# A two-layer hybrid trunk on one core: Newton steps with an operand in PSUM, weight quarters in another order, one projection tile in another bank, two weight slots awaited in parts

## Chip, cores and metric

The kernel runs on one core of one Trainium2 chip. The metric is the time of one execution on the device, in microseconds (us), as the median of several runs. Engines are called by the names of the profile: PE is TensorE, DVE is VectorE, ACT is ScalarE, POOL is GpSimd, SP is SyncE, whose queue here issues the weight loads.

## What is computed

The input x has 512 tokens of 1024 features; 16 learned meta tokens are put ahead, so there are 528 columns. Layer 0 is one input projection, a diagonal state-space mixer beside stick-breaking attention, and an output projection. Layer 1 is a gated linear recurrence (HGRN2) with its own projections, the last of them `out_c`. Every mixer and every MLP stands inside a residual with a layer norm behind it:

```python
h = layer_norm(ALPHA * h + mix, ln_mix_g[layer], ln_mix_b[layer])
hid = jnp.square(jax.nn.relu(h @ mlp_w_up[layer] + mlp_b_up[layer]))
h = layer_norm(ALPHA * h + hid @ mlp_w_down[layer] + mlp_b_down[layer], ...)

def layer_norm(x, g, b):
    mu = jnp.mean(x, -1); var = jnp.mean(jnp.square(x - mu), -1)
    return (x - mu) * lax.rsqrt(var + LN_EPS) * g + b
```

So there are four layer norms, numbered n = 0 to 3 in the code and called the first to the fourth in the text: behind `out_ab`, `down03`, `out_c` and `down13`. All is float32.

## The kernel before

**Layout.** The residual `h` lies transposed in SBUF: 8 chunks of 128 features by 528 tokens. Each float32 factor of a product is split into a high part that the fast matmul format holds exactly and a low part, the rest; a product is three matmuls (high by high, high by low, low by high). For activations these are `hh` and `hl`, for weights `wh` and `wl`.

**Weights.** All weight matrices come as a stream of slots of 128 x 2048 float32 (1 MB) through a ring of three (`RING`). For each slot SP issues the load into `raw` once PE has finished the slot three back (L632 to L636, semaphore `tile_done`); ACT makes the high part (`high`, L1569); the low part `raw - wh` is made by DVE for the slots in `LOWS_DVE` (L2277) and by POOL for those in `LOWS_POOL` (L695). PE waits for the low part in `arrived` (L857), then runs the slot's tiles. `G + 5` is the second slot of `out_c`. `FIRST_QUARTER` is the fourth slot of the stage `up10` (the first part of the second MLP): ACT and POOL make it in one quarter and then the other three, and PE waits for all of it. The slots of `down10` follow; the first of them gets its low part from DVE inside `hidden` (L2852), between the hidden tiles.

**PSUM.** Tiles alternate between bank pairs; a tile may start when the tile two before has been emptied (`free_bank`, L585). Stages of layer 1 use one bank of a pair of two. For `out_c`, tiles 0 and 1 are computed together, chunk by chunk, as the gated heads arrive (L1534 to L1539), tile 0 in bank 0 and tile 1 in bank 3; the rest of the stage is `run("out_c", ..., first=1)`.

**A layer norm** works in two halves of the tokens (a = 0, 1; 264 columns each in layer 0, 256 in layer 1). PE sums with a matrix of ones: the mean correction goes to bank 6 + a, the mean square to bank 4 + a. ACT squares the mean correction into `total`. DVE subtracts (`variance`, L2797, result in `total`), ACT makes a first guess of the inverse root with a logarithm and an exponential (`guess_inv_sqrt`, L1883, into `tmq`), and DVE does one Newton step in three dependent instructions (`inv_sqrt`, L2739 to L2744): guess squared, times -0.5 and the variance, plus 1.5 and times the guess; the result goes to bank 4 + a. `inv_sqrt` also serves the RMS norm of the recurrence (`finish`, L2954). Then for each of the 8 chunks DVE scales (`scale_`, L2811), ACT makes `hh` (L1940) and the shifted `h` (L1947), and POOL makes `hl` (L759).

**Behind the norm.** For n < 3 PE goes on with the next stage's first four tiles at once (`run_after`, L975): for each half it takes chunk by chunk, the products with `hh` (L988, L989) as soon as the high part is there, those with `hl` (L987) one step later. Then it goes to the third slot of that stage. POOL makes the third slot's low part in four quarters (`low_piece`, L724) that are put between its `hl` instructions by the table `PIECES`, whose keys are (half, chunk) and whose values are the quarters made behind that chunk. After the fourth quarter it adds 4 to `w_lo`, for which PE waits. All engines run their instructions in the order in which they are written.

## Time and profile before

| | us |
|---|---|
| median of 3 runs (1309.13 to 1309.89) | 1309.66 |
| the profiled execution | 1309.33 |
| its span from first to last instruction | 1307.6 |
| PE busy | 1274.3 (97%) |
| DVE busy | 820.3 (63%) |
| ACT busy | 634.3 (49%) |
| POOL busy | 334.7 (26%) |
| mean granted clock of PE | 0.994 of full speed |

The profile comes from one execution. Times in a timeline count from the start of the span. What stands in brackets at the end of a row is how long the engine had been idle before it and who ended that. An arrow reads "output <- inputs", L and a number is the line of the kernel, and x3 is a group of three consecutive instructions with their common time. Ends of matmuls are modelled, so the distance of two starts is more exact than a start and an end. A granted clock of 1.00 is 2.4 GHz, 0.50 is 1.2 GHz.

### The profile page before, as it was taken

Reading aid. Unit: us, or ns where it says so; the run is one execution under the profiler, and the core shown is the slowest. Engines: PE = TensorE matmul, PEld = TensorE weight load, DVE = VectorE, ACT = ScalarE, POOL = GpSimd, SP = SyncE. Lnnn points to the kernel's source line nnn. Section 1 sums busy time; section 2 is a strip of 40 time slices with the busy share of each in tenths; the row PEclk is TensorE's granted clock in tenths of the full one; section 3 lists DMA queues with packets and bytes.
Section 4 is the critical chain, followed back from the end, with each engine's and each line's share of the span. In section 5 each row is a group of like instructions: output and inputs, shape, how many; then the busy total and the mean of one; then the engine's idle time right before and its main releaser. Section 6 shows DMA issues by size and latency. Waiting matters only on the chain.

```text
span 1307.6 us, 23167 instructions
## 1 busy us (share of the span) xinstructions
PE 1274.3 (97%) x9734; PEld 1167.4 (89%) x9734; DVE 820.3 (63%) x1372; ACT 634.3 (49%) x981; POOL 334.7 (26%) x212
## 2 busy tenths in 40 slices
PE   7999999999999999999999999999999999999996
PEld 6999867989999999999898998987888898998984
DVE  6988775566567375483657456366666673745746
ACT  4344487465256154263565345364454472552634
POOL 0101173364200201102655135114651102011040
PEclk9999999999999999999999999999999999999998
DMA  6641200223323323223222222222222332233311
GB/s 192 148 109 35 67 1 1 98 65 97 97 70 125 97 73 122 82 89 119 68 66 65 65 66 70 89 68 78 84 70 92 97 128 95 88 111 97 97 65 65
DMA packets 112152, 111.50 MB, mean 85 GB/s; under 512 B 8144, under 2 KB 109728, under 8 KB 112048
## 3 DMA queue, kind: packets, MB, share of 16 engines
q1 hardware_dynamic: 108528, 106.77, 25.7%
q0 software_dynamic: 3120, 3.15, 1.5%
q8 instruction: 77, 1.26, 0.4%
q14 instruction: 27, 0.22, 0.1%
q10 hardware_dynamic: 400, 0.11, 0.0%
HBM read 107.91 MB, written 2.10 MB: 84 GB/s over the span
## 4 chain that ended last, share of the span: by engine, by line
PE 86%; DVE 5%; issue 3%; ACT 2%; POOL 2%; DMA 1%; POOLq 0%; SPq 0%; DVEq 0%
PE pb L879 47%; PE pb L1091 6%; PE pb L1093 6%; PE pb L1092 6%; PE pb L1052 2%; PE pb L1053 2%; PE pb L1054 2%; POOL hl L759 1%; PE pb L1333 1%; PE pb L1460 1%; PE pb L891 1%; PE pb L1331 1%; PE pb L987 1%; PE pb L1358 1%; PE pb L989 1%
## 5 line engine op out<-in xcount | busy, mean ns | idle before, releaser
L710 POOL TENSOR_TENSOR wl<-raw,wh 128x512 fp32r<-128x512 f32 (+2 forms) x71 | 196.2, 2780 | 682.9 <-ACT wh L1577 672.8
L879 PE MATMUL pb<-hidl,wh 128*128 128x264 f32 (+1 forms) x744 | 197.4, 320 | 0.0
L879 PE MATMUL pb<-hidh,wh 128*128 128x264 f32 (+1 forms) x744 | 197.3, 319 | 0.0
L879 PE MATMUL pb<-hidh,wl 128*128 128x264 f32 (+1 forms) x744 | 197.3, 319 | 0.0
L1577 ACT ACTIVATE wh<-raw 128x2048 fp32r<-128x2048 f32 x71 | 135.4, 1907 | 84.6 <-DMA raw<-in_mlp_w_down 61.6
L879 PE MATMUL pb<-hh,wh 128*128 128x264 f32 (+1 forms) x584 | 150.1, 318 | 2.6 <-POOL wl L710 1.1
L879 PE MATMUL pb<-hh,wl 128*128 128x264 f32 (+1 forms) x584 | 145.0, 310 | 0.0
L879 PE MATMUL pb<-hl,wh 128*128 128x264 f32 (+1 forms) x584 | 144.9, 309 | 0.0
L879 PEld LDWEIGHTS pb<-hidh,wh 128*128 128x128 f32 x744 | 123.6, 188 | 9.6
L879 PEld LDWEIGHTS pb<-hidh,wl 128*128 128x128 f32 x744 | 123.4, 188 | 9.7
L879 PEld LDWEIGHTS pb<-hidl,wh 128*128 128x128 f32 x744 | 123.4, 188 | 9.6
L879 PEld LDWEIGHTS pb<-hh,wh 128*128 128x128 f32 x584 | 95.2, 189 | 12.7 <-issue 3.5
L879 PEld LDWEIGHTS pb<-hl,wh 128*128 128x128 f32 x584 | 95.3, 188 | 6.3 <-issue 1.2
L879 PEld LDWEIGHTS pb<-hh,wl 128*128 128x128 f32 x584 | 95.1, 188 | 5.9
L2641 DVE TENSOR_TENSOR h<-h,pb 128x528 f32<-128x528 f32 (+1 forms) x32 | 22.2, 695 | 98.1 <-PE pb L879 98.1
L2270 DVE TENSOR_TENSOR wl<-raw,wh 128x2048 fp32r<-128x2048 f32 (+1 forms) x32 | 62.0, 1938 | 11.3 <-ACT wh L1577 11.2
L1052 PE MATMUL pb<-wh,hh 128*128 128x256 f32 (+1 forms) x216 | 63.5, 294 | 0.0
L1589 ACT ACTIVATE wh<-raw 128x1024 fp32r<-128x1024 f32 x24 | 25.4, 1057 | 73.4 <-DMA raw<-in_mlp_w_up 73.4
L1053 PE MATMUL pb<-wl,hh 128*128 128x256 f32 (+1 forms) x216 | 60.8, 282 | 0.0
L1054 PE MATMUL pb<-wh,hl 128*128 128x256 f32 (+1 forms) x216 | 60.8, 281 | 0.0
L988 PE MATMUL pb<-hh,wh 128*128 128x264 f32 (+1 forms) x192 | 50.4, 290 | 7.5 <-ACT hh L1940 7.1
L1093 PE MATMUL pb<-hh,wl 128*128 128x264 f32 (+1 forms) x192 | 54.7, 285 | 0.0
(489 smaller groups left out, 3255.6 us busy)
## 6 DMA issues: line engine op xcount, KB each, us to landing
raw<-in_mlp_w_up SPq DMA_DIRECT2D x32, 1024.0 KB, 5.3
raw<-in_mlp_w_down SPq DMA_DIRECT2D x32, 1024.0 KB, 5.1
raw<-in_w_in_c SPq DMA_DIRECT2D x16, 1024.0 KB, 5.3
raw<-in_w_in_ab SPq DMA_DIRECT2D x8, 1024.0 KB, 6.9
raw<-in_w_out_ab SPq DMA_DIRECT2D x4, 1024.0 KB, 5.0
raw<-in_w_out_c SPq DMA_DIRECT2D x4, 1024.0 KB, 5.1
wl<-in_w_in_ab POOLq DMA_DIRECT2D x3, 1024.0 KB, 11.6
x_tok<-in_x SPq DMA_DIRECT2D x2, 1024.0 KB, 8.0
```

The source lines that it names most:

```text
L710: pool.tensor_tensor(wl[:, c % RING, a:b], raw[:, c % RING, a:b], wh[:, c % RING, a:b].bitcast(F32), ALU.subtract).then_inc(w_lo, 4 // (le ...
L879: mm = pe.matmul(pb[:, bank + b, 0:z_ - a], lhs, rhs[:, a:z_], start=first and hi and k == 0, stop=last and k == len(todo) - 1)
L988: pe.matmul(o, lh, xh, start=kc == 0 and not (a and name == "q0"), stop=False, skip_group_check=True)
L1052: pe.matmul(o, hh[:, kc, a:a + rows], wh[:, c % RING, w], start=kc == 0, stop=False)
L1053: pe.matmul(o, hh[:, kc, a:a + rows], wl[:, c % RING, w], start=False, stop=False)
L1054: mm = pe.matmul(o, hl[:, kc, a:a + rows], wh[:, c % RING, w], start=False, stop=kc == KC - 1)
L1091: pe.matmul(o, lh, xh, start=first and kc == 0, stop=False, skip_group_check=True)
L1092: pe.matmul(o, lh, xl, start=False, stop=False, skip_group_check=True)
L1093: mm = pe.matmul(o, ll, xh, start=False, stop=kc == 3, skip_group_check=True)
L1577: act.activation(wh[:, c % RING, :], raw[:, c % RING, :], ACT.Copy).then_inc(w_hi, 1)
L1589: act.activation(high_[:, :, 0:P], wide[:, :, 0:P], ACT.Copy).then_inc(w_hi_a, 1)
L2270: ins = TT(wl[:, c % RING, q], raw[:, c % RING, q], wh[:, c % RING, q].bitcast(F32), ALU.subtract)
```

## The change

1. The layer norms' variance is written to its own PSUM bank (4 + a) in place of `total`. ACT's logarithm reads it there. The three Newton instructions become `inv_sqrt_banked`: variance times -0.5 and the guess, times the guess, plus 1.5 and times the guess, each in place in that bank. `finish` keeps `inv_sqrt`.
2. `PIECES`: of the four quarters of the third slot, the first alone stays behind the last chunk of the first half; the others go behind chunks 1, 4 and 7 of the second half (before: two behind the last chunk of the first half, then behind chunks 2 and 4).
3. Tile 2 of `out_c` goes to bank 1 in place of bank 0, and waits for the last `g` tile to be emptied in place of tile 0 of `out_c`. The low part of slot G + 5 is made by DVE in two halves (`low_half`); PE begins the slot after the first (`begun`) and waits for the second ahead of chunk 4.
4. For the fourth slot of `up10` PE waits for the first quarter, and ahead of chunk 2 for the rest.

```diff
--- before.py
+++ after.py
@@ -66,7 +66,7 @@
 QUAD_BANKS = ((4, 5, 6), (7, 2, 3))
 LOW_LN = {STAGES[name][0] + STAGES[name][1] + 2: n for n, name in enumerate(LN_STAGE[:3])}
 HALF_OUT = {0: 0, 2: 4}
-PIECES = {(0, 7): (0, 1), (1, 2): (2,), (1, 4): (3,)}
+PIECES = {(0, 7): (0,), (1, 1): (1,), (1, 4): (2,), (1, 7): (3,)}
 AFTER = {0: [("up00", 0), ("up00", 1), ("up00", 2), ("up00", 3)],
          1: [("f0", 0), ("f0", 1), ("q0", 0), ("q0", 1)],
          2: [("up10", 0), ("up10", 1), ("up10", 2), ("up10", 3)]}
@@ -343,7 +343,7 @@
                 return pb[:, b + 1, :]
             if name in ("glu", "out_ab") and t < 2:
                 return pb[:, b + 4:b + 6, 0:LH]
-            if name == "out_c" and t == 1:
+            if name == "out_c" and t in (1, 2):
                 return pb[:, b + 1, :]
             return pb[:, b, :] if name in TOK else pb[:, b:b + 2, 0:LH]
 
@@ -429,6 +429,7 @@
         mix_hi = sem("mix_hi")
         mix_ready = sem("mix_ready")
         mix_last = sem("mix_last")
+        out_half = sem("out_half")
         hid_ready = sem("hid_ready")
         summed = sem("summed")
         d_summed = sem("d_summed")
@@ -588,6 +589,8 @@
                 if t == 1:
                     return c12_out, 4 * QUADS.index("up" + name[4:]) + 4
                 return emptied(f"down{name[4]}{int(name[5]) - 1}", 6)
+            if name == "out_c" and t == 2:
+                return emptied("g", 7)
             by, n = EMPTIED[STAGES[name][2] + t - 2]
             return emptied_by[by], n
 
@@ -863,13 +866,22 @@
                 else:
                     pe.wait_ge(w_lo, 4 * LOWS_POOL.index(c) + 4)
 
+            def begun(c):
+
+                if c == FIRST_QUARTER:
+                    pe.wait_ge(w_lo, 4 * LOWS_POOL.index(c) + 2)
+                elif c == G + 5:
+                    pe.wait_ge(out_half, 1)
+                else:
+                    arrived(c)
+
             def products(name, t, c, w0, rh, rl, first, last, hi=True, lo=True):
 
                 lh, ll = wh[:, c % RING, w0:w0 + P], wl[:, c % RING, w0:w0 + P]
                 bank = 2 * ((STAGES[name][2] + t) % 2)
                 if name in ("glu", "out_ab") and t < 2:
                     bank += 4
-                if name == "out_c" and t == 1:
+                if name == "out_c" and t in (1, 2):
                     bank += 1
                 todo = [(lh, rh)] if hi else []
                 todo += [(lh, rl)] if lo else []
@@ -897,7 +909,7 @@
                 per = tiles // slots
                 for j in range(first, slots):
                     if not (quarters and j == 0):
-                        arrived(s0 + j)
+                        begun(s0 + j)
                     for k in range(per):
                         t = j * per + k
                         if t < tile:
@@ -914,6 +926,8 @@
                                 pe.wait_ge(*ready_(n))
                             if quarters and t == 0 and n % 2 == 0:
                                 pe.wait_ge(w_first, n // 2 + 1)
+                            if k == 0 and n == {FIRST_QUARTER: 2, G + 5: 4}.get(s0 + j, KC):
+                                arrived(s0 + j)
                             mm = products(name, t, s0 + j, kc * cols_ + k * P, rh[:, kc, :], rl[:, kc, :], n == 0, n == kcs - 1)
                             if between and n < kcs - 1:
                                 between(t, n)
@@ -1921,7 +1935,7 @@
                     act.activation(part(name, total[:, :], a), ln_part(name, 6, a), ACT.Square).then_inc(s1_squared, 1)
 
                 def guess(a):
-                    guess_inv_sqrt(part(name, total[:, :], a), part(name, tmq[:, 0, :], a), var_out, 2 * n + 1 + a)
+                    guess_inv_sqrt(ln_part(name, 4, a), part(name, tmq[:, 0, :], a), var_out, 2 * n + 1 + a)
 
                 for t in range(KC - 1):
                     if t == 4:
@@ -2743,6 +2757,13 @@
                 step(STT(t, t, -0.5, x_, ALU.mult, ALU.mult))
                 step(STT(o, t, 1.5, guess, ALU.add, ALU.mult))
 
+            def inv_sqrt_banked(guess, x_, n):
+
+                dve.wait_ge(guessed, n)
+                step(STT(x_, x_, -0.5, guess, ALU.mult, ALU.mult))
+                step(TT(x_, x_, guess, ALU.mult))
+                step(STT(x_, x_, 1.5, guess, ALU.add, ALU.mult))
+
             def layer_norm(n, scale):
 
                 name = LN_STAGE[n]
@@ -2797,7 +2818,7 @@
                 def variance(a):
                     dve.wait_ge(s1_squared, 2 * n + 1 + a)
                     dve.wait_ge(ln_s2, 2 * n + 1 + a)
-                    STT(part(name, total[:, :], a), ln_part(name, 4, a), LN_EPS, part(name, total[:, :], a), ALU.add,
+                    STT(ln_part(name, 4, a), ln_part(name, 4, a), LN_EPS, part(name, total[:, :], a), ALU.add,
                         ALU.subtract).then_inc(var_out, 1)
 
                 def settle_mean(m, a):
@@ -2805,8 +2826,7 @@
                     me.step(TT(hp, hp, ln_part(name, 6, a), ALU.subtract))
 
                 def root(a):
-                    inv_sqrt(part(name, tmq[:, 0, :], a), part(name, total[:, :], a), part(name, tmq[:, 1, :], a),
-                             ln_part(name, 4, a), 2 * n + 1 + a + (8 if n >= 2 else 0))
+                    inv_sqrt_banked(part(name, tmq[:, 0, :], a), ln_part(name, 4, a), 2 * n + 1 + a + (8 if n >= 2 else 0))
 
                 def scale_(m, a):
                     me.settle()
@@ -2973,6 +2993,13 @@
                 if n >= 2:
                     dve.wait_ge(mix_ready, 4 + n - 1)
                 STT((bc, lf)[n % 2][:, 16:L], on[:, n, 16:L], cols_b[:, 72 + n:73 + n], e, ALU.mult, ALU.mult).then_inc(ho, 1)
+
+            def low_half(k):
+
+                c, q = G + 5, slice(k * SLOT // 2, (k + 1) * SLOT // 2)
+                dve.wait_ge(w_hi, rank(c) + 1)
+                TT(wl[:, c % RING, q], raw[:, c % RING, q], wh[:, c % RING, q].bitcast(F32),
+                   ALU.subtract).then_inc(w_lo_dve if k else out_half, 1)
 
             def out_low(i):
 
@@ -3033,7 +3060,8 @@
                     low(G + 4)
                 if n == 7:
                     out_low(7)
-                    low(G + 5)
+                    low_half(0)
+                    low_half(1)
             layer_norm(2, ALPHA)
             mlp(1)
```

## Rows read from the trace of the kernel before

**Rows 1.** The chain that ended last, whole kernel: its shares by engine
```profile
PE 86%; DVE 5%; issue 3%; ACT 2%; POOL 2%; DMA 1%; POOLq 0%; SPq 0%; DVEq 0%
```

**Rows 2.** What TensorE waited for, whole kernel: total us, times, longest us
```profile
PE pb L988 <- ACT hh L1940: 7.1, 5, 2.6
...
PE pb L987 <- POOL hl L759: 3.3, 3, 1.1
```

**Rows 3.** Timeline of POOL and DVE, first norm: start, us, engine, line, operation
```profile
272.93 4.59 POOL L710 TENSOR_TENSOR wl<-raw,wh 128x2048 fp32r<-128x2048 f32 x1
...
275.02 0.43 DVE L2800 SCALAR_TENSOR_TENSOR total<-pb,total 128x264 f32<-128x264 f32 x1
...
276.40 1.41 DVE L2742 TENSOR_TENSOR tmq<-tmq 128x264 f32<-128x264 f32 x1 [0.27 <-ACT tmq L1888]
277.85 0.43 DVE L2743 SCALAR_TENSOR_TENSOR tmq<-tmq,total 128x264 f32<-128x264 f32 x1
```

**Rows 4.** Line L2742 in norms two, three, four: ns min/median/max, first and last start
```profile
L2742 DVE TENSOR_TENSOR tmq<-tmq x2: 425/912/1399, 641.5 to 653.2; 128x264 f32<-128x264 f32 x2
...
L2742 DVE TENSOR_TENSOR tmq<-tmq x2: 414/1104/1794, 936.1 to 949.6; 128x256 f32<-128x256 f32 x2
...
L2742 DVE TENSOR_TENSOR tmq<-tmq x2: 418/422/426, 1286.6 to 1295.5; 128x256 f32<-128x256 f32 x2
```

**Rows 5.** TensorE's timeline, norms one and three; then stretches with granted clock (third-last column)
```profile
280.05 0.36 PE L988 MATMUL pb<-hh,wh 128*128 128x264 f32 x1 [2.06 <-ACT hh L1940]
...
940.13 0.36 PE L988 MATMUL pb<-hh,wh 128*128 128x256 f32 x1 [2.57 <-ACT hh L1940]
...
942.00:943.00 1.00, 1.00 (x7) 1.00 (x6) 0.93 (x4) 0.91 (x3) 0.63 (x2) 0.50 0.00 0
...
280.05:294.52 14.47, 14.25 (x107) 13.49 (x108) 12.21 (x31) 12.58 (x28) 7.91 (x10) 1.00 0.13 44
...
940.13:956.00 15.87, 15.65 (x108) 14.70 (x108) 12.22 (x31) 12.60 (x29) 7.94 (x10) 0.89 0.08 26
```

**Rows 6.** Timeline of DVE, two dependent instructions in PSUM, third norm
```profile
921.88 0.70 DVE L2782 SCALAR_TENSOR_TENSOR pb<-pb,total 128x512 f32<-128x512 f32 x1
922.61 0.70 DVE L2783 TENSOR_TENSOR pb<-pb,h 128x512 f32<-128x512 f32 x1
```

**Rows 7.** Timeline of POOL, then TensorE, second half of the first norm
```profile
292.61 2.54 POOL L728 TENSOR_TENSOR wl<-raw,wh 128x512 fp32r<-128x512 f32 x2
295.12 2.16 POOL L759 TENSOR_TENSOR hl<-h,hh 128x264 fp32r<-128x264 f32 x3
...
301.44 2.18 POOL L759 TENSOR_TENSOR hl<-h,hh 128x264 fp32r<-128x264 f32 x3 [0.24 <-POOL wl L728]
...
295.90 0.51 PE L987 MATMUL pb<-hl,wh 128*128 128x264 f32 x2 [1.10 <-POOL hl L759]
...
306.58 0.40 PE L879 MATMUL pb<-hh,wh 128*128 128x264 f32 x2
```

**Rows 8.** Timeline of DVE, POOL and TensorE around the third projection tile (out_c)
```profile
898.10 2.28 DVE L2270 TENSOR_TENSOR wl<-raw,wh 128x2048 fp32r<-128x2048 f32 x1
...
899.41 5.44 POOL L710 TENSOR_TENSOR wl<-raw,wh 128x2048 fp32r<-128x2048 f32 x1 [7.13 <-ACT wh L1577]
...
899.51 0.39 PE L879 MATMUL pb<-mh,wl 128*128 128x512 f32 x1
901.19 0.47 PE L879 MATMUL pb<-mh,wh 128*128 128x512 f32 x1 [1.29 <-DVEq L2760]
```

**Rows 9.** Timeline of POOL, TensorE and DVE, last slot of up10 and the next
```profile
974.79 5.18 POOL L710 TENSOR_TENSOR wl<-raw,wh 128x512 fp32r<-128x512 f32 x2 [10.00 <-ACT wh L1574]
...
980.03 0.50 PE L879 MATMUL pb<-hh,wh 128*128 128x512 f32 x1 [1.14 <-POOL wl L710]
...
988.51 2.29 DVE L2270 TENSOR_TENSOR wl<-raw,wh 128x2048 fp32r<-128x2048 f32 x1
...
991.05 0.40 PE L879 MATMUL pb<-hidh,wh 128*128 128x512 f32 x1
```

## Prediction, made before the changed kernel was timed

> **What bounds the kernel now.** I read the shares of the chain that ended last first [rows 1]: TensorE (PE) carries 86% of it, VectorE (DVE) only 5%. An edit outside PE can therefore only pay where PE stands still. The second view is the table of what PE waited for [rows 2]. Two kinds of its rows belong to the layer norms: 7.1 us for the high parts of the normed activations (5 waits, the longest 2.6), and 3.3 us for their low parts (3 waits of 1.1), which GpSimd (POOL) makes. The third view is the order in time around each norm and around two weight slots [rows 3 to 9]. There the reader is to see four things: one DVE multiplication that lasts three to four times as long as its neighbours while POOL is running, a low clock behind the longest wait, a wait right behind two quarters on POOL, and two waits of PE for weights or a bank.
>
> Everything behind these places hangs on PE: weight loads are issued when PE has finished a slot, and evacuations follow its tiles. So what PE gains there is kept to the end, unless another row says otherwise. I look for such rows part by part. Times are those of the profiled execution (1309.33 us outside, span 1307.6); the median of the timed runs is 1309.66, so 0.33 is added at the end.
>
> **Part 1, the Newton step.** In the first norm POOL subtracts a whole weight slot from 272.93 for 4.59 us, to 277.52. The first multiplication of the root (L2742, both inputs in SBUF) starts at 276.40 and lasts 1.41 us; the next one, also all in SBUF, lasts 0.43 once POOL is done [rows 3]. In the other norms the same L2742 lasts 0.41 to 0.43 in one half, where POOL is idle [rows 4]. Its end here, 277.81, is 0.29 behind POOL's end: it stood until POOL was through. L2800, which has one input in PSUM, started at 275.02 in the middle of the same POOL instruction and lasted 0.43 us. So an input in PSUM takes the instruction out of POOL's way. After the change all three steps of the root have one. What goes: 1.41-0.43 = 0.98 in the first norm [rows 3], 1.399-0.425 = 0.97 in the second, 1.794-0.414 = 1.38 in the third, nothing in the fourth (418 to 426 ns in both halves) [rows 4]. The second halves' roots are not stalled and nothing changes there. Sum 3.33 us, and all of it is on the path: PE stands with no work when the root is late (2.06 us before the first product of the norm's first half, 2.57 in the third norm [rows 5]), and more of that idle is left than is taken away. What is late next is the same chain, DVE's first scaling, then ScalarE's (ACT) high part, only earlier. PE's own preparation was over when the wait began, and POOL's slot, which the second slot's products need, is over too (277.52 against a first product at 280.05-0.98 = 279.07).
>
> What the new operands cost: no row shows this very form (PSUM in and out in place, 256 or 264 wide). Two neighbours bound it. By duration, one PSUM input is free: 0.43 [rows 3]. By the distance in a dependent pair, a PSUM result read again from PSUM starts its successor 0.73 after itself at a length of 0.70, that is 0.03 later [rows 6]; the SBUF pair at 276.40 and 277.85 has 0.04. I take 0, and keep 0.1 us for each of five roots (four first halves, and the last one of the fourth norm, where DVE has no idle left) as the upper end: 0 to +0.5; a gain of 0.02 each is the lower end. The variance and ACT's logarithm change the memory of their operand in the same way and fall under the same bound.
>
> The Trainium skill, "VectorE: DVE Perf Modes", in its section on the TRN2 errata, gives a larger fixed cycle count for a VectorE instruction that reads PSUM than for one that reads SBUF (120 against 58 at 0.96 GHz). By it, two more PSUM reads in each of five roots would cost an estimated 0.65 us and the total would be 0.6 higher. The rows of this case do not show such a difference, so the sum goes by them.
>
> **What part 1 does to the clock.** Behind the 2.57 us wait of the third norm the granted clock is 0.50 in the microsecond from 942, so 1.2 GHz; behind the 2.06 us of the first norm it stays at 1.00 [rows 5]. The same 108 matmuls (107 in the first norm's record) take 15.87 us in one and 14.47 in the other [rows 5]: 1.4 us lost. With the root 1.38 earlier the third norm's wait is 2.57-1.38 = 1.19 us, shorter than the two that left the clock alone. I take the 1.4 us as won; the other end is 0.
>
> **Part 2, the quarters spread.** Before, POOL makes quarters 0 and 1 of the third slot (2.54 us, so 1.27 each) after the last low part of the first half, then three low parts of the second half from 295.12, 0.72 each. PE waits 1.10 us for the first one [rows 7]. It was ready at 295.90-1.10 = 294.80. With one quarter only ahead of it, that low part is there at 295.12+0.72-1.27 = 294.57: the wait goes whole. The second follows 0.72 later. Quarter 1 then stands ahead of the third low part, which comes when it came before, 295.12+2.16 = 297.28. PE runs 88 matmuls from 295.90 to 306.58, 0.12 us each, and asks for the third part 22 matmuls behind the first, at 298.6; 1.10 earlier is 297.5: 0.2 in hand, the tightest place. Quarter 2 now stands behind two more low parts and quarter 3 behind the last, so those low parts come earlier than before. The work of POOL is the same, so what ended at 301.44+2.18 = 303.62 with a low part now ends there with quarter 3. The slot is wanted at 306.58-1.10 = 305.48: 1.9 us in hand. Three norms at 1.10, 1.13 and 1.07 make 3.3 us [rows 2, 7]. Lower end: 0.3 us a norm lost where the 0.2 fails, so 2.4 in all.
>
> **Part 3, third projection tile and the slot in halves.** PE's last product of the first pair of tiles starts at 899.51 and the next comes at 901.19; at 0.23 us a product it could come at 899.74, so 1.45 us are open (the profile counts 1.29 as idle) [rows 8]. Two things hold it: the low part of slot G+5 (DVE, 898.10 for 2.28, to 900.38), and then the evacuation of tile 0, whose bank tile 2 wanted (named as the releaser). The new bank was emptied by the last gate tile long before. The first half of the low part is ready about 1.14 to 1.25 us after 898.10, so by 899.35 at the latest, ahead of 899.74. The second half ends where the whole did, about 900.4 to 900.5, and PE asks for it 12 products later, at 902.5. Gain 1.45 (ends: 1.29 and 1.45). The tile after it wants the bank of tile 1 at 905.2, and DVE empties that tile right behind the one that released PE at 901.19. One place is tight: POOL starts its own slot subtraction at 899.41 and stood until DVE was through (5.44 us instead of 4.6) [rows 8]. DVE's second half starts at about 899.25, 0.16 before that.
>
> **Part 4, slot up10+3 in two waits.** PE starts this slot at 980.03; it could at 978.74, 1.29 us earlier. POOL's two instructions run from 974.79 to 979.97, the first quarter done by 976.1; PE would use the rest six products later, at 980.1, just when it is there [rows 9]. But 48 products later, at 991.05, PE goes to the next slot, and its low part is made by DVE from 988.51 for 2.29, to 990.80. DVE reaches it without a pause, late because POOL held it up at 974.8 to 980, and this change does not move that. PE would come at 989.76 and wait until about 990.9. Of 1.29 won, 0.15 is left: the wait moves from one slot to the next. I count 0.15 (ends 0 and 1.29).
>
> **Sum.** 3.33 + 1.4 + 3.3 + 1.45 + 0.15 = 9.6 us. 1309.33 - 9.6 = 1299.7, and with 0.33 for the median 1300.0.
>
> **The rivals.**
> - *The clock still falls in the third norm.* For it: the clock is granted by activity, and the shift moves every pause in time. Against: the new pause is under half the one that made it fall. 1300.0 + 1.4 = 1301.4.
> - *POOL gets in between DVE's two halves of G+5.* POOL's 4.6 us from 899.41 would end at 904.0, DVE's second half at 905.2, and PE, which wants it at 902.5, would wait 2.7 us. 1302.7, both with the clock 1304.1. Against: 0.16 us of lead, with both engines' start hanging on ACT. In the Trainium skill, "SBUF — State Buffer", in the list under the engine and DMA doors, the SBUF port pair that VectorE and GpSimd share is held for one whole instruction by whoever starts first; by it, two halves give POOL a chance that one instruction did not, and the rows on POOL's 5.44 us agree that the later one stands still.
> - *Part 4 pays in full,* because the slot behind it isn't what PE waits for: 1298.9. Against: the DVE row at 988.51.
> - *Slower: the third slot's last quarter comes too late for PE.* It is now the last thing that POOL does. Its place is the end of each run after a norm, its margin 1.9 us. If the 12 POOL instructions of the second half were each held up by DVE as the one at 899.41 was (0.84 us), the quarter would come 10.1 late and cost 8.2 a norm, 24.6 in three, against 9.6: 1324.6. It decides for slower from 5.1 us of lateness a norm on. Against: all DVE instructions there read PSUM, and none of the POOL rows is stretched.
> - *The operand in PSUM doesn't free the instruction* (POOL holds it all the same): parts 1 and clock give nothing, 1304.7. Against: L2800.
>
> **Chances.** Forecast, its details within 0.8: 0.62. Clock still falls 0.11; POOL between the halves 0.07; part 4 in full 0.08; PSUM doesn't free 0.04; other small losses that land between 1301 and 1307 0.04; slower rival 0.02; within the noise 0.02. The range 1298.6 to 1302.8 leaves out the last four, and some of the tails. A difference under 0.2% (2.6 us) can't be told from none here; every case but the last two is beyond it: faster 0.96, same 0.02, slower 0.02.
>
> **What would show it right or wrong.** Right: the root's first step at 0.43 us in all norms while POOL runs; PE's wait for the high part down to about 1.1, 1.1 and 1.2 us; granted clock 1.00 right through the third norm; no wait for POOL's low parts in the norms; no wait of PE before the third projection tile; PE's wait at up10+3 gone, and a new one of about 1.1 us for DVE's low part of the slot behind it. Wrong: a root step still over 1 us, a clock of 0.5 near 935, a DVE subtraction of the second half over 2 us, or a wait at the third slot behind a norm.

## The result, and the profile after

The changed kernel takes 1299.1 us (median of 4 runs, 1298.77 to 1299.32), the kernel before 1309.8 beside it (4 runs, 1309.13 to 1312.67): ratio 0.9914, 95% interval 0.9897 to 0.9931. The profiled execution took 1298.77 us outside, span 1297.0. The forecast was 1300.0 (1298.6 to 1302.8); the gain is 10.7 us where 9.6 was expected. Two later executions of the kernel before, of 1395 and 1779 us at a mean granted clock of 0.85 and 0.66, are left out of every time below.

First the chain that ended last, by engine, of the changed kernel; it answers to [rows 1]:

```profile
PE 89%; DVE 7%; ACT 3%; issue 1%; DMA 0%; DVEq 0%; SPq 0%
```

TensorE's share is up from 86%, and POOL is out of the chain. Then two rows of what TensorE waited for (total us, times, longest), answering to [rows 2]:

```profile
PE pb L1002 <- ACT hh L1954: 3.7, 5, 1.2
PE pb L891 <- DVE wl L2284: 1.6, 2, 0.9
```

The waits for the high parts went from 7.1 to 3.7 us, the longest from 2.6 to 1.2. The row for POOL's low parts (3.3 us) is gone. Of the two waits in the second row, 0.9 is the one behind up10+3, and the other (0.65 at 44.43) was there before (0.67 at 44.70). Now the timelines (start, us, engine, line, operation, in brackets the idle time before), in the order of the prediction's parts. The root in the first norm beside POOL's slot, and its first step in the third norm, where POOL's instruction runs from 926.74 to 931.32, answering to [rows 3, 4]:

```profile
272.60 4.58 POOL L713 TENSOR_TENSOR wl<-raw,wh 128x2048 fp32r<-128x2048 f32 x1
...
276.05 0.44 DVE L2763 SCALAR_TENSOR_TENSOR pb<-pb,tmq 128x264 f32<-128x264 f32 x1 [0.25 <-ACT tmq L1902]
276.53 0.44 DVE L2764 TENSOR_TENSOR pb<-pb,tmq 128x264 f32<-128x264 f32 x1
277.00 0.44 DVE L2765 SCALAR_TENSOR_TENSOR pb<-pb,tmq 128x264 f32<-128x264 f32 x1
...
929.78 0.43 DVE L2763 SCALAR_TENSOR_TENSOR pb<-pb,tmq 128x256 f32<-128x256 f32 x1 [0.25 <-ACT tmq L1902]
```

No step of the root is longer than 0.44 us, though POOL's instruction (272.60 to 277.18) covers the first two from end to end. From one step's start to the next are 0.48 and 0.47 us; before, the two steps in SBUF that were not held up started at 277.85 and 278.31, 0.46 apart. TensorE, first products and first low-part products, answering to [rows 5, 7]:

```profile
278.74 0.36 PE L1002 MATMUL pb<-hh,wh 128*128 128x264 f32 x1 [1.07 <-ACT hh L1954]
...
293.35 0.39 PE L1001 MATMUL pb<-hl,wh 128*128 128x264 f32 x1
...
641.64 0.36 PE L1002 MATMUL pb<-hh,wh 128*128 128x264 f32 x1 [1.06 <-ACT hh L1954]
...
932.43 0.36 PE L1002 MATMUL pb<-hh,wh 128*128 128x256 f32 x1 [1.19 <-ACT hh L1954]
```

The wait before the second half's low part (1.10 in rows 7) is away, and the norms' waits are 1.07, 1.06 and 1.19. Of the third norm, the stretch around its first product (us, busy time of PE, PEld, DVE, ACT, POOL, granted clock, DMA share, GB/s); the clock is 1.00, where 942 to 943 had 0.50:

```profile
931.00:941.00 10.00, 8.68 (x67) 8.15 (x66) 7.80 (x21) 7.24 (x16) 4.02 (x6) 1.00 0.33 105
```

The third projection tile and the slots of up10 and down10, answering to [rows 8, 9]:

```profile
893.33 2.35 DVE L3001 TENSOR_TENSOR wl<-raw,wh 128x1024 fp32r<-128x1024 f32 x2
...
894.64 5.55 POOL L713 TENSOR_TENSOR wl<-raw,wh 128x2048 fp32r<-128x2048 f32 x1 [7.13 <-ACT wh L1591]
...
894.96 0.39 PE L891 MATMUL pb<-mh,wh 128*128 128x512 f32 x1
...
964.22 5.24 POOL L713 TENSOR_TENSOR wl<-raw,wh 128x512 fp32r<-128x512 f32 x2 [8.84 <-ACT wh L1588]
...
977.98 2.28 DVE L2284 TENSOR_TENSOR wl<-raw,wh 128x2048 fp32r<-128x2048 f32 x1
...
980.32 0.50 PE L891 MATMUL pb<-hidh,wh 128*128 128x512 f32 x1 [0.90 <-DVE wl L2284]
```

The product at 894.96 comes 0.23 us behind its neighbour, without a wait; the wait at up10+3 (1.14) is gone and one of 0.90 stands at the next slot, for the DVE row above it.

How far ahead of its old time each landmark lies gives the gain by place. It takes only start times, not the modelled ends. "First low part" is TensorE's first product with a low part of the norm's second half, at which POOL's wait stood:

| landmark | before | after | ahead by | gained since the last |
|---|---|---|---|---|
| DVE, last addition ahead of norm 1 | 272.43 | 272.11 | 0.32 | 0.32 (no part of the change lies ahead of it) |
| first product, norm 1 | 280.05 | 278.74 | 1.31 | 0.99 |
| first low part, second half | 295.90 | 293.35 | 2.55 | 1.24 |
| first product, norm 2 | 645.12 | 641.64 | 3.48 | 0.93 |
| first low part, second half | 660.90 | 656.13 | 4.77 | 1.29 |
| third projection tile | 901.19 | 894.96 | 6.23 | 1.46 |
| first product, norm 3 | 940.13 | 932.43 | 7.70 | 1.47 |
| first low part, second half | 957.17 | 946.79 | 10.38 | 2.68 (1.4 of it the clock) |
| first product of down10 | 991.05 | 980.32 | 10.73 | 0.35 |

Two yardsticks for these differences: between the fourteen profiles of this case the first row alone lies anywhere from 272.11 to 272.98, so a total of one profile against another is uncertain by several tenths; and from the first product of down10 to the end all of them take 316.5 to 316.7 us.

### The profile page after: what moved, and what is told of

It is laid out like the page before. It is cut to its first block, busy times and chain, and to the rows that moved or that the text cites. A ratio compares the mean times of both kernels' runs of the same rounds, so it can differ in the third digit from the quotient of the medians.

```text
span 1297.0 us, 23167 instructions
## 1 busy us (share of the span) xinstructions
PE 1273.0 (98%) x9734; PEld 1166.1 (90%) x9734; DVE 816.5 (63%) x1373; ACT 633.6 (49%) x981; POOL 334.7 (26%) x212
## 4 chain that ended last, share of the span: by engine, by line
PE 89%; DVE 7%; ACT 3%; issue 1%; DMA 0%; DVEq 0%; SPq 0%
PE pb L891 48%; PE pb L1105 6%; PE pb L1107 6%; PE pb L1106 6%; PE pb L1066 2%; PE pb L1067 2%; PE pb L1068 2%; PE pb L1002 1%; PE pb L1001 1%; PE pb L1003 1%; PE pb L1347 1%; PE pb L1474 1%; PE pb L903 1%; PE pb L1345 1%; PE pb L1372 1%
## 5 line engine op out<-in xcount | busy, mean ns | idle before, releaser
L891 PE MATMUL pb<-hh,wh 128*128 128x264 f32 (+1 forms) x584 | 149.7, 318 | 2.1 <-DVE wl L2249 0.7
L891 PE MATMUL pb<-hl,wh 128*128 128x264 f32 (+1 forms) x584 | 144.6, 309 | 0.0
L2284 DVE TENSOR_TENSOR wl<-raw,wh 128x2048 fp32r<-128x2048 f32 (+1 forms) x31 | 59.7, 1927 | 11.2 <-ACT wh L1591 11.2
L1106 PE MATMUL pb<-hl,wh 128*128 128x264 f32 (+1 forms) x192 | 54.5, 284 | 0.0
```

What stands on the lines that cost most here:

```text
L891: mm = pe.matmul(pb[:, bank + b, 0:z_ - a], lhs, rhs[:, a:z_], start=first and hi and k == 0, stop=last and k == len(todo) - 1)
L1106: pe.matmul(o, lh, xl, start=False, stop=False, skip_group_check=True)
L2284: ins = TT(wl[:, c % RING, q], raw[:, c % RING, q], wh[:, c % RING, q].bitcast(F32), ALU.subtract)
```

## The experiments

"Before" was timed again beside each group: medians 1310.4 (23 runs), 1310.6 (27), 1310.7 (9) and 1310.4 (15). These 74 runs lie between 1308.6 and 1314.9, so on the whole above the first sets. That spread became a question of its own; x1 and x5 are about it.

**p1_newton: part 1 alone.**

```diff
+            def inv_sqrt_banked(guess, x_, n):   # x_ is the norm's PSUM part
+                step(STT(x_, x_, -0.5, guess, ALU.mult, ALU.mult))
+                step(TT(x_, x_, guess, ALU.mult))
+                step(STT(x_, x_, 1.5, guess, ALU.add, ALU.mult))
```

> Only part 1 (the Newton step in PSUM) on the kernel before. Theory: the stall behind POOL goes in three norms (0.98 + 0.97 + 1.4 us) and with the shorter pause of the third norm its low clock (1.4): 4.6 to 4.9 us faster, about 1305.0; the root's first step 0.43 us in all halves, granted clock 1.00 right through the third norm. Rival, the operand in PSUM does not free the instruction: 0 and the step still at 1.4 to 1.8 us. Rival, the clock falls by its own phase: 3.4 us and 0.5 still in the third norm.

Measured: 1303.86 (1303.48 to 1303.93), ratio 0.9947 (0.9935 to 0.996). The three steps of the first norm are 0.44 us each beside POOL, the waits for the high parts fall to 3.6 us with the longest 1.1, and the clock stays at 1.00 in all three norms. It is worth 6.5 us against the median of before, where 4.6 to 4.9 were expected, and 5.4 profiled run against profiled run. The second is 3.4 of stall, 1.4 of clock and some 0.6 more, of which about 0.35 lies between the third projection tile and the third norm's first product (37.22 us where before has 38.94, against a stall of 1.37); its cause is open. The first holds more clock than that one fall.

**p2_pieces: part 2 alone.**

```diff
-PIECES = {(0, 7): (0, 1), (1, 2): (2,), (1, 4): (3,)}
+PIECES = {(0, 7): (0,), (1, 1): (1,), (1, 4): (2,), (1, 7): (3,)}
```

> Only part 2 (the quarters spread) on the kernel before. Theory: the wait for the first low part goes in three norms; the idle rows say 3.3 us, start to start in the changed kernel says up to 3.8: about 1306.1, and the low clock of the third norm stays, since the pause ahead of it is not touched. Rival, the third slot comes too late: a wait of PE at its first product, and less than 3 us.

Measured: 1306.5 (1304.99 to 1309.21), 0.9971 (0.996 to 0.9982): 3.9 us. The wait for POOL's low parts is gone in all norms, and no wait at the third slot takes its place. The rival that had the last quarter come too late is refuted. The clock still falls in the third norm.

**p3_tile_halves: part 3 alone.**

```diff
-            if name == "out_c" and t == 1:
+            if name == "out_c" and t in (1, 2):
...
-                    low(G + 5)
+                    low_half(0)
+                    low_half(1)
```

> Only part 3 (tile 2 in another bank and slot G+5 in two halves) on the kernel before. Theory: 1.45 us faster, about 1308.2, no wait of PE before the third tile, and the low clock of the third norm stays. Rival, POOL comes in between the halves: 1.3 us slower and a wait of 2.7 us inside the third tile.

Measured: 1307.22 (1305.83 to 1309.75), 0.9971 (0.9961 to 0.9981): 3.2 us in the medians, for a wait of 1.45. No wait is left before the third tile. What else differs is the clock, and here the prediction had it wrong. Its profiled run lies near the long end of its set (1308.93, where the shortest is 1305.83) and has a fall in the first and one in the second norm, none in the third. The other 1.7 us of the medians would be fewer falls in most of its runs than before has; that is inferred from the spread, as no profile shows such a run. The first product of the second norm, and the granted clock behind it:

```profile
646.45 0.53 PE L1000 MATMUL pb<-hh,wh 128*128 128x264 f32 x1 [2.04 <-ACT hh L1952]
```

```profile
647.00:648.00 1.00, 1.00 (x6) 1.00 (x6) 0.96 (x4) 0.77 (x2) 0.00 (x0) 0.50 1.08 367
```

A pause of 2.04 us is followed by half the clock here, and the 2.57 us pause of its third norm is not. In [rows 5] it is the other way round. The length of the pause doesn't decide it by itself.

**p4_slot: part 4 alone.**

```diff
+                if c == FIRST_QUARTER:
+                    pe.wait_ge(w_lo, 4 * LOWS_POOL.index(c) + 2)
+                    return
```

> Only part 4 (slot up10+3 awaited in two parts) on the kernel before. Theory: PE's wait of 1.14 us at the slot goes and one of about 1 us for DVE's low part of the slot behind it comes: 0 to 0.2 us, about 1309.5. Rival, it pays in full: 1.29 us, about 1308.4.

Measured: 1310.43 (1308.84 to 1311.72), 1.0 (0.9991 to 1.0009). The wait moved to the next slot:

```profile
990.42 0.50 PE L886 MATMUL pb<-hidh,wh 128*128 128x512 f32 x1 [0.91 <-DVE wl L2279]
```

Start against start, 991.05 became 990.42, but 0.26 of that lead was there at the third norm's first low part (957.17 and 956.91), so 0.37 was won on the way. By the times alone the part can't be told from nothing; the rival's 1.29 us lies just outside the interval. The place of this wait isn't fixed by part 4 alone. In the profiles of x1 and x5, which leave part 4 out, TensorE waits at the next slot too (0.95 and 1.04 us for DVE's low part) and not at up10+3. From the third norm's first low part to the first product of down10 the seven profiles without part 4 whose quarters are in the old order take 33.68 to 33.90 us, those of p4, after and after_again 33.51 to 33.53: the part is worth 0.15 to 0.4.

**p3a_bank: of part 3 the bank alone; p3b_halves: of it the two halves alone.** The diffs are the upper and the lower half of the one under p3_tile_halves.

> Of part 3 only the other bank, on the kernel before; slot G+5 stays one instruction and one wait. Theory: PE waits for the whole low part, ready 2.28 us after its start, and goes on 0.7 us earlier than before: 0.7 us faster. If the bank were the whole of it: 1.45.

> Of part 3 only the two halves, on the kernel before; tile 2 still waits for the evacuation of tile 0. Theory: nothing gained, 0 to -0.1 us, since the evacuation ends last; PE's wait before the third tile stays at 1.3. If the slot were what PE waited for: 1.3 us faster.

Measured: 1309.28 (1307.84 to 1310.85), 0.9992 (0.9983 to 1.0001), and 1310.15 (1308.57 to 1311.09), 0.9997 (0.9988 to 1.0006); neither can be told from no change by its time. The third tile's first product, with the bank alone and then with the halves alone:

```profile
900.76 0.50 PE L881 MATMUL pb<-mh,wh 128*128 128x512 f32 x1 [0.54 <-DVE wl L2272]
```

```profile
902.72 0.47 PE L887 MATMUL pb<-mh,wh 128*128 128x512 f32 x1 [1.36 <-DVEq L2770]
```

With the bank free, TensorE still waits 0.54 us for the whole low part; with half a low part it still waits 1.36 for the bank. From the product before to this one are 1.68 us before, 0.94 with the bank alone, 1.76 with the halves alone and 0.23 with both. So the bank alone wins 0.74, as expected, the halves alone nothing, and both together 1.45. [rows 8] names one releaser, the bank; there were two waits on top of each other.

**x1_filler: the kernel before, kept busy in the third norm's pause.** The 16 extra matmuls write a bank that the first product starts afresh.

```diff
                 pe.wait_ge(centred, 13 * n + 12)
+                if n == 2:
+                    for _ in range(16):
+                        pe.matmul(ahead(tiles[0][0], 0, 0), half_w[:, :], mh[:, 0, NMETA:NMETA + 256], ...)
```

> The kernel before with 16 extra matmuls on PE (256 columns, about 1.9 us, into a bank whose content the next product overwrites) in its pause ahead of the third norm's first product; the root still stalls. It tells the clock's share from the stall's. Theory: the pause without work shrinks below 1 us, the clock stays at 1.00, and the stretch of 108 matmuls takes 14.5 in place of 15.9 us: 1.4 us faster, about 1308.3, although the root is as late as before. Rival, the clock falls for another reason: no change, 0.50 in the third norm.

Measured: 1308.27 (1307.3 to 1310.19), 0.9984 (0.9975 to 0.9993): 2.3 us, where 1.4 was expected. The stalled root step is still there, the first product still waits for the high part (0.70), and the clock reads 1.00 in the whole norm. From the third norm's first product to its first low part TensorE takes 15.71 us, before 17.04 for the same work: a fall costs 1.33 here. So the clock has its own price, apart from the stall. The spread is still 2.9 us: the pauses of the first two norms were left as they were.

**x5_filler_all: the same in all three norms.**

```diff
+                for _ in range((12, 12, 16)[n]):
+                    still = (gh[:, 0, 0:LH], hidh[0][:, 0, :][:, 0:LH], mh[:, 0, NMETA:NMETA + 256])[n]
+                    pe.matmul(ahead(tiles[0][0], 0, 0), half_w[:, :], still, ...)
```

> The kernel before with extra matmuls in all three of TensorE's pauses ahead of a norm's first product (12, 12 and 16 of them, columns 264, 264 and 256, on data that lies still; their result is overwritten). Nothing else is changed, so the stalled root step and every other wait stay. Theory (each fall of the clock costs about 1.4 us, and the kernel before has between one and four falls, which makes both its mean and its spread): no granted clock under 1.00 between the first and the third norm, a median of 1307.5 to 1308.3 (one fall's price of 1.4 below the profiled run of before, 1309.33) and a spread over the runs under 1 us, where before has 3 to 4. Rival one (the spread comes from elsewhere, transfers say): a spread as before's and a median within 1 us of the kernel with the filler in the third norm alone, 1308.3. Rival two (the extra matmuls themselves delay the first products): TensorE's first product of a norm later than 280.05 and 645.12 by more than 0.3 us, and no gain.

Measured: 1307.62 (1307.36 to 1308.13, 11 runs), 0.9979 (0.997 to 0.9988). The first products of the three norms are where they were (that of the second at 645.04, before 645.12), and no stretch behind these norms has a clock under 1.00:

```profile
279.98 0.39 PE L988 MATMUL pb<-hh,wh 128*128 128x264 f32 x1 [0.52 <-ACT hh L1943]
...
940.05 0.39 PE L988 MATMUL pb<-hh,wh 128*128 128x256 f32 x1 [0.58 <-ACT hh L1943]
```

```profile
942.00:943.00 1.00, 1.00 (x9) 0.95 (x9) 0.93 (x4) 0.92 (x3) 0.64 (x2) 1.00 0.00 0
```

The spread is 0.8 us where before has 3.1 in the same session (1308.86 to 1311.92). That is what the theory asked for. Rival one falls by the spread (the median, 0.65 from 1308.3, would have fitted it too), rival two by the start times. The kernel before loses 2.7 us a run to the clock, about two falls of 1.4; its profile showed one.

The mean granted clock that the record has of every run says the same. Of the 74 runs of before, the 14 at 0.994 to 0.996 have a median of 1309.0 us (1308.6 to 1309.5), the 19 at 0.993 one of 1310.3, the 32 at 0.992 one of 1311.1, the nine lower ones one of 1312.1; all 11 of x5 read 0.995 or 0.996. Before's time goes up as its clock goes down, and its fastest run of all (1308.60) still lies 1.0 us above x5's median: by these numbers hardly a run of before has no fall at all.

**x2_second_sbuf: the changed kernel, with only the root's second step all in SBUF.**

```diff
-                step(STT(x_, x_, -0.5, guess, ALU.mult, ALU.mult))
-                step(TT(x_, x_, guess, ALU.mult))
-                step(STT(x_, x_, 1.5, guess, ALU.add, ALU.mult))
+                step(STT(t_, x_, -0.5, guess, ALU.mult, ALU.mult))
+                step(TT(t_, t_, guess, ALU.mult))
+                step(STT(x_, t_, 1.5, guess, ALU.add, ALU.mult))
```

> The changed kernel with the result of the Newton step's first instruction in SBUF, so that the second one has both inputs in SBUF, and only it. Theory, POOL's instruction holds off any DVE instruction with two inputs in SBUF until it ends: the second step starts at about 276.5, lasts until 0.29 us behind POOL's end, about 1.0 us in the first two norms and 1.3 in the third, and 0.43 in the other halves; 0.5 + 0.5 + 0.9 = 1.9 us slower than the changed kernel, about 1301.0, the clock still at 1.00. Rival, only the squaring of the guess (one SBUF tensor read twice) was slow: the second step at 0.43 and no loss, 1299.1.

Measured: 1302.16 (1300.72 to 1303.98), 0.9937 (0.9924 to 0.9949): about 3 us behind the changed kernel, where 1.9 was expected. In the third norm:

```profile
927.94 4.60 POOL L713 TENSOR_TENSOR wl<-raw,wh 128x2048 fp32r<-128x2048 f32 x1
...
931.00 0.42 DVE L2763 SCALAR_TENSOR_TENSOR tmq<-pb,tmq 128x256 f32<-128x256 f32 x1 [0.25 <-ACT tmq L1902]
931.46 1.36 DVE L2764 TENSOR_TENSOR tmq<-tmq 128x256 f32<-128x256 f32 x1
```

The step with the PSUM input passes beside POOL, and the next, whose inputs are both in SBUF, lasts until 932.82, 0.28 behind POOL's end. The stall sits in the operand, not in the place of the instruction. The stalls (0.96, 0.96 and 1.36 us instead of 0.44) sum to about 2.0; the pause ahead of the third norm's first product grows to 2.11 us, the clock falls there once more (0.50 from 935), which was not expected, and the spread is back at 3.3 us. Behind the pauses of 1.59 and 1.58 us in the first two norms it stays at 1.00. By the Trainium skill, "SBUF — State Buffer", in the list under the engine and DMA doors, a VectorE operation with two SBUF inputs and a GpSimd operation that reads SBUF exclude each other for a whole instruction. These rows agree, with either kind of step.

**after_again, x3_low_earlier and x4_pool_between ran together.** The first is the changed kernel itself; the second lets DVE make the low part of the slot behind up10+3 one step sooner; the third makes POOL start its slot before DVE's second half, which is the prediction's second rival by force.

```diff
-                    if t == 6:
+                    if t == 5:
                         low(STAGES[name][0] + 4)
```

```diff
                     low_half(0)
+                    dve.wait_ge(w_hi, rank(G + 6) + 1)
+                    for _ in range(4):
+                        step(dve.memset(lbp[:, 0, 0:1], 0.0))
                     low_half(1)
```

The first has no edit.

> The changed kernel again, as the neighbour for the next two: 1299.1 us.

> The changed kernel with DVE's low part of the first down slot one hidden tile earlier (ahead of tile 5 in place of tile 6, both layers). It tests where part 4's gain went. Theory: PE waited 0.9 us for just this low part in layer 1 and 0.6 us at some slot that DVE makes in layer 0; the low part is then ready 2 us before PE comes, hidden tile 5 comes 2.3 us later and is still in time: 0.7 to 1.0 us faster, about 1298.2, and PE's wait there gone. Rival, the hidden tiles are as tight as the slot: the wait moves on to them, no gain.

> The changed kernel with DVE made to wait between its two halves of slot G+5 until POOL may start its own slot, and four tiny writes on top, so that POOL comes first. It measures the price of the rival in which POOL gets in between. Theory: DVE's second half waits for the 4.6 us of POOL's instruction and PE waits for it inside the third tile: 2.7 us slower than the changed kernel, about 1301.8. If the two shared the memory: under 1 us slower.

Measured: 1299.31 (1298.71 to 1299.61), 0.9913 (0.9899 to 0.9926); 1297.79 (1297.67 to 1299.29), 0.9905 (0.9891 to 0.9918); 1302.95 (1301.34 to 1303.49), 0.9939 (0.9926 to 0.9953).

x3 is the fastest version of all by its median, by 1.5 us where 0.7 to 1.0 was expected. Its profiled run is the slowest of the four and shows no gain: from the third norm's first product to that of down10 it takes 48.01 us, after_again 47.87. The wait at down10 is gone; the 0.7 us of L2284 that the list still has is the wait at the start of the kernel (44.98), which the edit doesn't touch, so what was expected of layer 0 didn't come. In layer 1 DVE's next work started 0.58 us after POOL had begun its first quarter, and TensorE had to wait for POOL:

```profile
965.01 6.25 POOL L713 TENSOR_TENSOR wl<-raw,wh 128x512 fp32r<-128x512 f32 x2 [9.12 <-ACT wh L1588]
...
965.59 2.32 DVE L2628 TENSOR_TENSOR traw<-h 128x1024 f32<-128x1024 f32 x1
...
971.31 0.50 PE L891 MATMUL pb<-hh,wh 128*128 128x512 f32 x1 [0.93 <-POOL wl L713]
```

This meeting isn't the edit's doing. The profile of x2, without the edit, has the same (POOL 6.09 us, DVE's L2628 2.32, TensorE 0.93 at 974.09, and no wait at down10), while after and after_again have the other order (DVE's L2628 4.51 and 4.52, no wait of TensorE there, 0.90 and 0.91 at down10). So without the edit either order costs about 0.9 us at one of two places. I take x3's other three runs, 0.2 us apart, for runs in the order that costs nothing with the edit; that is not shown, since none of them was profiled, and it would explain 0.9 of the 1.5.

x4, the three engines in order of time, and the clock behind the wait:

```profile
893.26 1.22 DVE L3001 TENSOR_TENSOR wl<-raw,wh 128x1024 fp32r<-128x1024 f32 x1
...
894.57 4.58 POOL L713 TENSOR_TENSOR wl<-raw,wh 128x2048 fp32r<-128x2048 f32 x1 [7.13 <-ACT wh L1591]
...
894.96 5.27 DVE L3001 TENSOR_TENSOR wl<-raw,wh 128x1024 fp32r<-128x1024 f32 x1
...
900.29 0.69 PE L891 MATMUL pb<-mh,wh 128*128 128x512 f32 x1 [2.48 <-DVE wl L3001]
```

```profile
901.00:902.00 1.00, 1.00 (x3) 0.78 (x3) 0.85 (x2) 1.00 (x1) 0.00 (x0) 0.50 0.08 16
```

The rival's mechanism is real: an instruction of 1.22 us lasts 5.27, TensorE waits 2.48 (2.7 were worked out), and the clock falls behind it, which the 2.7 didn't count. It costs 3.6 us. In the changed kernel itself the rival doesn't come true: POOL started at 894.64, and DVE's two halves took 2.35 together.

**The clock over all runs.** From inside or behind the last norm on the clock is low in every profile (from 1296.5 in before's, from 1280.9 in after's). That is not counted, since all of them take the same 316.5 to 316.7 us from down10 to the end. Falls ahead of it in the profiled run, its time, and the time less 1.4 us a fall:

| kernel | falls | profiled us | less 1.4 each | spread of its runs |
|---|---|---|---|---|
| before | 1 | 1309.33 | 1307.9 | 3 to 6 |
| x1_filler | 0 | 1307.3 | 1307.3 | 2.9 |
| x5_filler_all | 0 | 1307.89 | 1307.9 | 0.8 |
| p3b_halves | 2 | 1310.73 | 1307.9 | 2.5 |
| p3a_bank | 1 | 1308.87 | 1307.5 | 3.0 |
| p4_slot | 1 | 1308.84 | 1307.4 | 2.9 |
| p3_tile_halves | 2 | 1308.93 | 1306.1 | 3.9 |
| p2_pieces | 1 | 1305.69 | 1304.3 | 4.2 |
| p1_newton | 0 | 1303.93 | 1303.9 | 0.5 |
| x2_second_sbuf | 1 | 1302.07 | 1300.7 | 3.3 |
| after | 0 | 1298.77 | 1298.8 | 0.6 |
| after_again | 0 | 1299.61 | 1299.6 | 0.9 |
| x3_low_earlier | 0 | 1299.29 | 1299.3 | 1.6 |
| x4_pool_between | 1, at the third tile | 1303.04 | 1301.6 | 2.2 |

Less the falls, the four parts alone give 4.0, 3.6, 1.8 and 0.5 us, together 9.9, and the whole gives 9.1. With the falls, the medians of the four give 6.5, 3.9, 3.2 and 0.0 = 13.6, and the whole 11.3. I read that as each part removing or moving falls, none of which can be removed twice; the falls of the timed runs were not counted one by one.

## Why the prediction was right, and where it was not

The time came out inside the range, and the mechanisms of parts 1 to 4 held. One step failed in its mechanism, the clock; part 2 was sized 0.5 us too small.

*Part 1* held in mechanism and size: 0.99 + 0.93 + 1.47 = 3.4 us against 3.33, no cost of the PSUM operands (forecast between -0.1 and +0.5), next in line the same chain. x2 shows that the operand was the reason. One count in the prediction is off: it speaks of two more PSUM reads in each root, and all three steps now read the bank; its sum didn't use them, and the steps last 0.44 us against 0.43 either way.

*The clock* is the step that failed. The prediction counted one fall of the granted clock, in the third norm, and none in the others: it read "behind the 2.06 us of the first norm it stays at 1.00" and took from it that such a pause leaves the clock alone, so that one fall of 1.4 us was all there was to win. In its one profiled run that was so, and there the term came out as worked out. But p3_tile_halves and p3b_halves have falls behind pauses of 2.04 to 2.08 us, p3_tile_halves has none behind 2.57, and x5 puts the price for the timed runs at 2.7 us: the term was half its size. Right about it was only that the shorter pauses leave the clock alone: none of 1.1 to 1.2 us has a fall behind it at a norm in the profiles of p1, after, after_again, x3 and x4. The 1.4 itself was read from two stretches of unequal width (108 matmuls of 256 columns against 264); for the same work it is 1.33 with the filler (x1) and 1.44 without the stall (p1). The prediction's median for before, 1309.66 of three runs, was itself low against 1310.4 to 1310.7 of four larger sets, which by luck hid a part of the error. Against the 1310.7 timed beside it the changed kernel, run again, gains 11.3 us.

*Part 2*: 1.24, 1.29 and 2.68 - 1.4 = 1.28 us (1.24 against p1, which has no fall there either: 15.60 and 14.36 us from the first product to the first low part), together 3.8 against 3.3. The mechanism held; the size was taken from the idle that the profile shows (1.10, 1.13, 1.07), and start to start each place was worth 0.15 to 0.2 more. At part 3 the prediction had chosen the start-to-start number (1.45) over the idle (1.29), and that one was right to 0.01; it should have done so here. The feared 0.2 in hand held: no wait for a low part.

*Part 3*: 1.46 against 1.45, both waits as told. p3a and p3b show that the bank alone is worth half of it and the halves alone nothing.

*Part 4*: 0.35 (0.15 to 0.4 by the other profiles) against 0.15; the wait moved as told, 0.90 at the next slot. x3 takes that wait away by moving DVE's low part, so its place was what set the wait; that the time is won in full is seen in its median alone.

*The sum*: on the profiled runs 10.6 came out of 9.6: 0.5 from part 2, 0.2 from part 4, 0.1 from part 1, 0.3 that lies ahead of everything changed (the first addition ahead of norm 1), and 0.1 lost again behind down10. *The rivals*: the slower one and the operand that frees nothing are refuted by p2 and p1. POOL between the halves is possible and priced (x4), but didn't happen in the profiles. Part 4 in full didn't come.

Open: p1's 0.6 us beyond stall and clock, and why the parts alone sum to 0.8 more than the whole; both are no larger than the 0.9 by which single profiles differ ahead of every edit. Which of the pauses of about 2 us a run pays for was not settled, only how many.

## What to carry to other kernels

Here an instruction of VectorE with two SBUF inputs that stood beside a long one of GpSimd was freed by one input in PSUM, at no cost in its own duration (0.44 us against 0.43); look for it wherever a short operation is three times as long as its neighbour. A wait is sized by the distance between starts, not by the idle shown, and a releaser that is named may hide a second one as long. An instruction cut in two opens a gap into which another engine's can get (1.22 us became 5.27 in x4), so look at who could start there. If a kernel's runs spread by several us and another's by half a us, count the clock's falls before any difference of single edits is believed: a pause of TensorE just above 2 us here cost 1.4 us in some executions and nothing in others.

## What was not expected of the hardware

- Whether the granted clock falls to 0.50 (1.2 GHz) behind a pause of about 2 us differs between kernels that run the same code up to there. In the first two norms, pauses of 2.08 and 2.04 us have a fall behind them in p3_tile_halves, and 2.06 and 2.03 have none in before. In the third norm 2.57 has one in before and none in p3_tile_halves. In the profiled runs none came at a norm behind 1.6 us or less.
- A fall costs 1.3 to 1.4 us at either place. In the third norm it is 1.33 (x1 against before, the same work). In p3b_halves, where it falls in the first, the first product of that norm comes 0.18 us behind before's (280.23 against 280.05) and that of the second norm 1.47 behind (646.59 against 645.12), 1.3 more. Sixteen matmuls (2.3 us) put into the pause take it away though their result is thrown away.
- The order in which VectorE and GpSimd reach the memory that they share is worth whole microseconds: one of two instructions of the same size took 1.22 us, the other 5.27, when GpSimd had started 0.39 us earlier.
